# Prompt columns of an attention output projection moved into the sample-attention stage that precedes it

**Profiler page.** The page is one execution under the profiler, slowest core; times in us unless marked ns, Lnnn a source line. Parts: engine busy times, 40 slices in busy tenths (PEclk is TensorE's granted clock), DMA queues, the critical chain, the costliest instruction groups (busy, mean ns, idle before and its releaser), DMA issues. The chain is left out here.

```text
span 1978.2 us, 34736 instructions
## 1 busy us (share of the span) xinstructions
PE 1584.5 (80%) x12711; PEld 1150.1 (58%) x12711; DVE 775.8 (39%) x1818; ACT 518.2 (26%) x1359; POOL 194.5 (10%) x287
## 2 busy tenths in 40 slices
PE   4999987788869688877699978886766689698774
PEld 3888877677747445444587765653433366345442
DVE  1888652356641311111234346665545422211112
ACT  2121582123210212111221116775211111122110
POOL 0111002212110031111200000000000000311110
PEclk8999995888869789999799978998778879799997
DMA  3777764300016779995466450004899838599995
GB/s 127 246 251 255 256 224 181 135 30 5 5 54 239 276 319 423 424 424 244 158 193 206 144 206 1 1 2 170 287 354 356 315 136 325 186 413 424 425 413 170
DMA packets 130922, 445.20 MB, mean 225 GB/s; under 512 B 22033, under 2 KB 27666, under 8 KB 112722
## 3 DMA queue, kind: packets, MB, share of 16 engines
q1 hardware_dynamic: 114562, 423.05, 56.6%
q0 software_dynamic: 11008, 17.89, 2.5%
q10 hardware_dynamic: 5200, 2.23, 0.4%
HBM read 426.97 MB, written 44.42 MB: 238 GB/s over the span
## 5 line engine op out<-in xcount | busy, mean ns | idle before, releaser
L436 PE MATMUL proj_acc<-h_gdn,proj_w 128*128 128x272 f32 x1024 | 238.5, 395 | 13.9 <-DMA proj_w<-in_gdn_w 13.9
L436 PEld LDWEIGHTS proj_acc<-h_gdn,proj_w 128*128 128x128 f32 x1024 | 196.3, 192 | 55.0 <-DMA proj_w<-in_gdn_w 14.4
L2373 PE MATMUL nfront_acc<-mix,nfront_w 128*128 128x272 f32 x640 | 153.3, 400 | 0.0
L2016 PE MATMUL moe_acc<-moe_gu,mix 128*64 128x256 f32 x1024 | 126.3, 409 | 22.5 <-DMA moe_gu<-in_w_gate_up 19.7
L2373 PEld LDWEIGHTS nfront_acc<-mix,nfront_w 128*128 128x128 f32 x640 | 123.8, 194 | 26.4 <-issue 0.4
L2016 PE MATMUL moe_acc<-moe_gu,moe_room 128*64 128x256 f32 x1024 | 116.8, 387 | 13.6 <-issue 13.6
L2016 PEld LDWEIGHTS moe_acc<-moe_gu,mix 128*64 128x64 f32 x1024 | 85.3, 148 | 68.2 <-issue 39.4
L2016 PEld LDWEIGHTS moe_acc<-moe_gu,moe_room 128*64 128x64 f32 x1024 | 81.0, 140 | 54.7 <-issue 25.8
L290 DVE TENSOR_REDUCE first_sums<-proj_raw 128x2560 f32 (+1 forms) x32 | 98.6, 3081 | 29.4 <-DMA proj_raw<-in_cmp_pool 29.4
L290 DVE TENSOR_REDUCE nsa_past_c<-nfront_raw 128x64 f32<-128x2048 f32 x20 | 45.7, 2286 | 122.4 <-DMA nfront_raw<-in_cmp_pool 122.4
L1861 POOL COPY moe_src<-moe_table 128x4 uint32 (+1 forms) x36 | 6.6, 188 | 846.3 <-DVE moe_table L1763 846.3
(11 more groups left out here) (552 smaller groups left out, 2705.2 us busy)
## 6 DMA issues: line engine op xcount, KB each, us to landing
moe_gu<-in_w_gate_up SPq DMA_DIRECT2D x64, 2048.0 KB, 24.2
moe_down<-in_w_down SPq DMA_DIRECT2D x64, 1024.0 KB, 27.1
ring_rest_kv<-in_slc_pool SPq DMA_DIRECT2D x184, 256.0 KB, 5.0
proj_raw<-in_cmp_pool SPq DMA_DIRECT2D x176, 256.0 KB, 3.7
nfront_raw<-in_cmp_pool SPq DMA_DIRECT2D x80, 256.0 KB, 3.4
ring_kv_first<-in_slc_pool SPq DMA_DIRECT2D x72, 256.0 KB, 5.0
proj_w<-in_gdn_w SPq DMA_DIRECT2D x32, 512.0 KB, 4.2
nfront_w<-in_nsa_w SPq DMA_DIRECT2D x20, 512.0 KB, 3.3
```

The lines of the kernel that those rows point to most:

```text
L436: mm = pe.matmul(acc[s][:, a, 0:HALF], w[s][:, k, :], g.hT[:, k, a * HALF:(a + 1) * HALF], start=(k == 0), stop=(k == KT - 1))
L2016: mm = pe.matmul(gu_bank[m][H, 0:FF], ln.xT[:, k, H], w.gu[:, k, m * FF:(m + 1) * FF], start=(k == 0), stop=(k == KT - 1))
L2373: mm = pe.matmul(acc[s][:, a, 0:HALF], w[s][:, k, :], g.hT[:, k, a * HALF:(a + 1) * HALF], start=(k == 0), stop=(k == KT - 1))
```

**Old kernel.**

| what | value |
|---|---|
| time, median of 3 runs | 1974.33 us (1968.22 to 1974.52) |
| profiled execution: its own time / its span | 1980.08 us / 1978.2 us |
| PE busy / weight load / DVE / ACT / POOL | 80% / 58% / 39% / 26% / 10% of the span |
| sample attention, 8 batches | about 1378 to 1601 us of the span |
| moe1, from the first product to the first expert | 1603.6 to 1704.3 us |
| moe1, experts | 1704.3 to about 1954 us |
| PE, DMA share, 1525 to 1550 us | 17.81 of 25 us busy, DMA 0.96 |
| PE, DMA share, 1625 to 1650 us | 25.00 of 25 us busy, DMA 0.62 |
| PE, DMA share, 1750 to 1775 us | 23.15 of 25 us busy, DMA 1.01 |

**Task.**

```python
D_MODEL, SEQ, DEC_BATCH, DEC_SEQ, PAST_LEN = 1024, 512, 8, 4, 4096

# end of the attention of layer 1, for the prompt (T = 512) and for the samples (8 x 4)
y = o.reshape(B, T, NSA_Q_W).astype(xn.dtype) @ w_out        # the second output projection
# x = x + y, then the channel mixer reads rms_norm(x, gain)

def rms_norm(x, gain):
    y = x * lax.rsqrt(jnp.mean(x * x, axis=-1, keepdims=True) + NORM_EPS)
    return y * gain

def hier_moe(xn, w_grp, b_grp, w_exp, b_exp, w_gate, w_up, w_down):
    x2 = xn.reshape(B * T, D)
    grp_prob = softmax(x2 @ w_grp + b_grp)                   # 4 groups
    grp_w, grp_i = lax.top_k(grp_prob, 1)
    exp_logits = (x2 @ w_exp + b_exp).reshape(-1, 4, 8)      # 32 experts
    # the best two experts of the chosen group, weights by softmax
    ...
    h = silu(x2 @ w_gate[e]) * (x2 @ w_up[e])                # 1024 -> 256, each expert
    y = sum_e combine[e] * (h @ w_down[e])
```

**Patch.** In sample attention, TensorE now multiplies one whole tile of the output weight by the 512 prompt columns ahead of batch 0 and after the sums of batches 0 to 6 (8 tiles). After the sums of each batch's chunks it makes that tile's prompt logits and sums of squares; VectorE adds the product to the residual and gathers the logits in a new buffer `g.routed`; ScalarE squares. Each next weight tile is loaded by SyncE in front of a page group, and after the last product 5 tiles are loaded a second time into the prompt columns of `g.mix`. The scores of the compressed branch move into the bank of the sums, so those for batch i + 2 wait for VectorE to have read the sums of batch i. In moe1 only the 32 new columns are multiplied; the remaining 3 weight tiles are loaded at its start into the buffer of the last prefetched expert, whose own weights are loaded after the products. Rows of the prompt are turned and scaled before and between these products. In both layers the store of the rows for the gather is issued from ScalarE's queue, no longer from SyncE's behind the weight loads.

```diff
@@ moe_stage: which buffers hold what @@
+EARLY_WO = 5
+
+
+def parked_wo(g, n):
+
+    if n == EARLY_WO - 1:
+        return g.wo_first[:, :, :].rearrange("p (a b) c -> p a (b c)", a=2)
+    return g.mix[:, 2 * n:2 * n + 2, 0:SEQ]
+
+
+def moe_stage(nc, g, name, layer, gain0, w_d, early):
 
     assert 2 * TOKENS < EMPTY
     NT = TILES + 1
-    n_log = GROUPS + EXPERTS
+    n_log = N_LOG
     SPLIT = 2 * P
     with Stage(nc, name) as st:
         weights = [ExpertWeights(g, st, s, layer) for s in range(2 * MOE_SLOTS)]
...
         rows = [g.wo_first[:, :, :].rearrange("p k c -> p (k c)"), room1[:, 0:D_MODEL]]
+        lane_x = rows[0]
         sq = [room1[:, D_MODEL + s * TOKENS:D_MODEL + (s + 1) * TOKENS] for s in range(2)]
-        squares = st.sb("squares", [P, TOKENS])
+        if early:
+            rows = [room1[:, s * D_MODEL:(s + 1) * D_MODEL] for s in range(2)]
+            sq_new = room1[:, 2 * D_MODEL:2 * D_MODEL + KT * NEW].rearrange("p (m t) -> p m t", t=NEW)
+            last = weights[2 * MOE_SLOTS - 1].gu[:, :, :].rearrange("p k c -> p (k c)")
+            late_wo = [last[:, n * D_MODEL:(n + 1) * D_MODEL].rearrange("p (k c) -> p k c", c=P)
+                       for n in range(KT - EARLY_WO)]
+        else:
+            squares = st.sb("squares", [P, TOKENS])
...
@@ moe_stage, SyncE: loads @@
             def _(sp):
-                sp.dma_start(wo[1], w_d[1]).then_inc(loaded[1], 16)
+                if early:
+                    for n in range(KT - EARLY_WO):
+                        sp.dma_start(late_wo[n], w_d[EARLY_WO + n]).then_inc(loaded[n], 16)
+                else:
+                    sp.dma_start(wo[1], w_d[1]).then_inc(loaded[1], 16)
                 sp.dma_start(router_w[:, :, :], g.d["router_w"][layer]).then_inc(router_in, 16)
                 sp.dma_start(router_b[:, :], g.d["router_b"][layer]).then_inc(router_in, 16)
                 sp.wait_ge(cleared, 1)
                 sp.dma_start(g.d["table"], g.table[:, :, :]).then_inc(emptied, 16)
-                for m in range(2, KT):
-                    sp.wait_ge(multiplied, m - 1)
-                    sp.dma_start(wo[m % 2], w_d[m]).then_inc(loaded[m % 2], 16)
-                    load_piece(sp, m - 2)
-                for n in range(KT - 2, 4 * MOE_SLOTS):
-                    load_piece(sp, n)
-                for t, n in enumerate(rows_of):
-                    sp.wait_ge(rows_out, t + 1)
-                    sp.dma_start(g.d["h_rows"][t * P:t * P + n, :], rows[t % 2][0:n, :]).then_inc(stored[t % 2], 16)
+                pieces = list(range(4 * MOE_SLOTS))
+                if early:
+                    last_slot = [n for n in pieces if n // 4 == MOE_SLOTS - 1 and n % 2]
+                    for n in pieces:
+                        if n not in last_slot:
+                            load_piece(sp, n)
+                    sp.wait_ge(multiplied, KT)
+                    for n in last_slot:
+                        load_piece(sp, n)
+                else:
+                    for m in range(2, KT):
+                        sp.wait_ge(multiplied, m - 1)
+                        sp.dma_start(wo[m % 2], w_d[m]).then_inc(loaded[m % 2], 16)
+                        load_piece(sp, m - 2)
+                    for n in pieces[KT - 2:]:
+                        load_piece(sp, n)
 
...
@@ moe_stage, TensorE @@
                     n = rows_of[t]
-                    pe.wait_ge(added, KT) if t < 2 else pe.wait_ge(rows_out, t - 1)
+                    if t == TILES if early else t < 2:
+                        pe.wait_ge(added, KT)
+                    if t >= 2:
...
+                def wo_new(m, k):
+
+                    if m >= EARLY_WO:
+                        return late_wo[m - EARLY_WO][:, k, :]
+                    return parked_wo(g, m)[:, k // 4, (k % 4) * P:(k % 4 + 1) * P]
+
+                def route_new(m):
+                    pe.wait_ge(added, m + 1)
+                    if m == 0:
+                        pe.wait_ge(folded, 1)
+                    first = pe.matmul(new_logits, g.xT[:, m, SEQ:TOKENS], router_w[:, m, :], start=(m == 0),
+                                      stop=(m == KT - 1))
+                    pe.wait_ge(squared, m + 1)
+                    second = pe.matmul(new_sums, sq_new[:, m, :], g.const("ones")[:, 0:2], start=(m == 0),
+                                       stop=(m == KT - 1))
+                    return first, second
+
+                def by_new():
+                    turn_rows(0)
+                    turn_rows(1)
+                    for m in range(KT):
+                        if m >= EARLY_WO:
+                            pe.wait_ge(loaded[m - EARLY_WO], 16)
+                        if m >= 2:
+                            pe.wait_ge(added, m - 1)
+                        for k in range(KT):
+                            mm = pe.matmul(new_bank[m % 2][:, 0:NEW], wo_new(m, k), src[:, k, SEQ:TOKENS], start=(k == 0),
+                                           stop=(k == KT - 1))
+                        mm.then_inc(multiplied, 1)
+                        if m:
+                            route_new(m - 1)
+                        if m == KT // 2:
+                            turn_rows(2)
+                            turn_rows(3)
+                    first, second = route_new(KT - 1)
+                    first.then_inc(logits_turned, 1)
+                    second.then_inc(summed, 1)
+                    turn_rows(TILES)
+                (by_new if early else by_tile)()
...
@@ moe_stage, ScalarE @@
+                def root(part, n, cols, total):
+                    act.activation(rstd[0:n, cols], total, ACT.Ln, bias=g.eps[0:n, 0:1], scale=1.0 / D_MODEL
+                                   ).then_inc(logged, 1)
+                    act.wait_ge(logged, part + 1)
+                    act.activation(rstd[0:n, cols], rstd[0:n, cols], ACT.Exp, scale=-0.5).then_inc(rooted, 1)
+                    act.wait_ge(rooted, part + 1)
+
+                def square_new(m):
                     act.wait_ge(added, m + 1)
+                    act.activation(sq_new[:, m, :], g.xT[:, m, SEQ:TOKENS], ACT.Square).then_inc(squared, 1)
...
                 def rows_copied(t):
...
                     n = rows_of[t]
                     act.activation(rows[t % 2][0:n, :].rearrange("p (a c) -> p a c", a=2), turned[t % 2][0:n, :, :],
                                    ACT.Copy, scale=rstd[0:n, t:t + 1]).then_inc(rows_out, 1)
-                rows_copied(0)
-                rows_copied(1)
+                    act.wait_ge(rows_out, t + 1)
+                    act.dma_start(g.d["h_rows"][t * P:t * P + n, :], rows[t % 2][0:n, :]).then_inc(stored[t % 2], 16)
+
+                def by_new():
+                    root(0, P, slice(0, TILES),
+                         g.routed[:, TILES * n_log:].rearrange("p (t n) -> p t n", n=2)[:, :, 0])
+                    rows_copied(0)
+                    rows_copied(1)
+                    for m in range(KT):
+                        square_new(m)
+                        if m == KT // 2 - 1:
+                            rows_copied(2)
+                            rows_copied(3)
+                    act.wait_ge(summed, 1)
+                    root(1, NEW, slice(TILES, NT), new_sums[:, 0:1])
+                    rows_copied(4)
+
+                if early:
+                    by_new()
+                else:
+                    by_tile()
+                    rows_copied(0)
+                    rows_copied(1)
                 act.wait_ge(dve_step, at["group logits"])
                 act.activation(e_grp[:, :, :], e_grp[:, :, :], ACT.Exp).then_inc(act_done, 1)
-                rows_copied(2)
-                rows_copied(3)
+                if not early:
+                    rows_copied(2)
+                    rows_copied(3)
                 act.wait_ge(dve_step, at["pair logits"])
                 act.activation(e2[:, :, :], e2[:, :, :], ACT.Exp).then_inc(act_done, 1)
-                rows_copied(4)
+                if not early:
+                    rows_copied(4)
                 act.preload_act_table_set(SILU_SET)
 
                 def copy_x(ln, r):
...
         g.passes = ctx.enter_context(nc.sbuf_tensor(name + "_passes", [1, 1], I32))
-        moe_stage(nc, g, name, layer, gain0, w_out)
+        moe_stage(nc, g, name, layer, gain0, w_out, early=y_out is not None)
         if y_out is not None:
             gather_results_stage(nc, g, name + "_results", y_out)
...
+        with nc.sbuf_tensor("routed", [P, ROUTED], F32) as g.routed:
+            nsa(nc, g)
+            moe(nc, g, "moe1", 1, LN_FFN + KT, g.d["nsa_wo"], g.d["y"])
...
@@ moe @@
-        ps_new, ps_cmp = st.ps("new"), st.ps("cmp")
+        ps_new, ps_wo = st.ps("new"), st.ps("wo")
         ps_turn = [st.ps(f"turn{n}") for n in range(2)]
         ps_out, ps_end = st.ps("out_acc"), st.ps("end")
+        ps_cmp = ps_out[:, P:P + 2 * BLOCKS]
+        router_w = st.sb("router_w", [P, KT, N_LOG])
...
@@ sample_attention_stage @@
```

(175 more changed lines are left out.)

8 lines of the change are left out of this document (6 added, 2 removed).

**After the run.** Run time went up by 2.3%.

The changed kernel took 2014.95 us (median of 4 runs, 2011.34 to 2018.6) against 1971.28 us before (4 runs, 1967.68 to 1974.52). The ratio is 1.0234, 95% interval [1.021, 1.0258]: slower by 44 us, where 1950 us had been forecast. (The median before has a fourth run in it that the table of the first part has not.)

The account below looks back on a forecast made before the run. The prediction took TensorE as the limit in moe1's front and, in sample attention, saw almost full DMA queues with TensorE busy 18.2 of 27 us. 1974 - 55 - 6 + 36 = 1949, rounded to 1950 us, between 1931 and 1970.

Parts of the forecast that it names:

- 55 us saved in the front of the second expert stage: moe1's front: logits 47 us earlier and, with VectorE's stall gone, experts starting about 55 us earlier.
- 6 us saved in the first layer by the stores: First layer, rows stored in the same order: of a 7.7 us stall like moe1's, 6 us counted as gone.
- 36 us paid in sample attention: Sample attention: 25 us for seven longer batches and 11 us for the product ahead of batch 0.
- the growth of a batch: Sample attention: each batch 3.5 us longer than 26.84 us, 25 us for seven.
- the page wait absorbs part: Sample attention: the 2.4 us wait for pages absorbs some of the about 8.5 us of added work.
- The forecast price of the product, 7.2 us: Sample attention: one tile by 512 prompt columns costs 7.2 us, about 8.5 with logits and squares.
- A TensorE that idles less should be granted more clock: Sample attention: TensorE, idling less, should be granted more than 0.82 of its clock.
- The first logits: moe1's front: 64 small products and turned rows take about 23 us, so the logits come 47 us earlier.
- VectorE's 7.7 us stall: moe1's front: VectorE's 7.7 us wait for ScalarE, held up by row stores, was to go.
- the start of the experts does set the end: moe1: the streamed expert weights follow the experts' start, so the full 55 us count as removed.
- The product ahead of batch 0: Sample attention, ahead of batch 0: the first product adds 11 us.

**Why the prediction was wrong.**

The forecast was 1950 us, made up of 55 us saved in the front of the second expert stage, 6 us saved in the first layer by the stores, and 36 us paid in sample attention. Measured were 2015 against 1971 us. The front did save time and sample attention did pay, but all terms were mis-sized: by 43 us in the batches, 17 us in the front, 6 us in the stores, which saved nothing that can be measured, and 2 us ahead of batch 0. Together that is 68 of the 69 us between the forecast change (-25 us) and the measured one (+44 us).

- **Main cause: a whole tile's product stands in line on the loop that each batch goes through, and the waits that it could have filled stay empty.** The step that failed is the growth of a batch, put at 3.5 us and 25 us in all: a batch of sample attention went from 27.6 to 37.3 us (softening to softening, mean of seven), 9.7 us each and 68 us in all. The forecast saw TensorE busy 18 of 27 us and let 8.5 us more work lengthen a batch by 3.5. But the idle 8.8 us are four short waits within a chain: 2.9 us for VectorE behind the compressed scores, 2.4 us for pages ahead of the last scores, 1.75 us for VectorE's maxima and 1.7 us for ScalarE's exponentials, with the sums behind them. A block of work that is put between two links of the chain is added to it whole. The trace shows it: VectorE idles 9.37 us ahead of the maxima of the compressed scores while the product runs, and TensorE then still waits 1.6, 2.4 and 1.7 us for VectorE and ScalarE. It was shown by moving it. With the product's bank emptied earlier a batch took 32.9 us. With the same product cut into four parts besides, three of them at those waits, it took 27.9 us and the kernel 1950.67 us, ratio to the kernel before 0.9903 [0.987, 0.9935]. Work, weight tiles and second loads were the same, so neither the amount of work nor the traffic was what cost 68 us. With seven of the eight matmuls of each tile left out where they stood, a batch took 30.7 us.
- **How the 10.7 us of one batch (26.84 to 37.5 us) add up in the rows.** From the start of the turns to the folded sums 9.85 became 12.83 us (+3.0: logits and squares 1.9 us, the rest slower matmuls); from there to the compressed scores 0.31 became 11.31 us (+11.0: wait for the bank 2.19 us, product 8.80 us); from there to the importance 3.34 became 2.03 us (-1.3, as VectorE had combined the outputs meanwhile); and from there to the next turns 13.34 became 11.35 us (-2.0, with the 2.4 us wait for pages gone). So the forecast that the page wait absorbs part was right, and with the 1.3 us of VectorE's wait it was all that was absorbed. The rows of the kernel before are these: folded sums, compressed scores, importance.

```profile
1540.78 0.38 PE L3176 MATMUL satt_end<-satt_both_sum,nsa_consts 128*128 128x2 f32 x2
1541.09 0.43 PE L3064 MATMUL satt_cmp<-nsa_past_c,nsa_qb 128*32 128x128 f32 x8
1544.43 0.49 PE L3076 MATMUL satt_cmp<-satt_pc,nsa_consts 128*128 128x128 f32 x2 [2.92 <-DVE satt_pc L3262]
```

- **A term that was missing: the wait for the product's bank.** VectorE gathers the logits behind its three combining operations, and the next product writes the same bank. With that one gather moved into an earlier idle time of VectorE the kernel took 1989.77 us, 25 us less than the change. That is 4.4 us for each batch though the wait is 2.2: without the pause the product took 7.11 us, not 8.80. The forecast price of the product, 7.2 us, was that of a TensorE at full clock (1.00 where its rate was read).
- **"A TensorE that idles less should be granted more clock" came true only in small part** as the change stood: 0.82 before, 0.86 after, as each batch still had several pauses. It came true with the product spread: 1.00. The Trainium skill, "TensorE: Matmul & The Clock Gate", section "HAM oscillation — how this bites in real kernels", describes a kernel in which each block of work starts at the low clock again because the engine has waited for data ahead of it. The traces here agree, though the pause is shorter than the waits of that example: the product took 8.80 us at a granted clock of 0.80 behind the 2.2 us pause, and 7.11 us at 1.00 without one.
- **The front of the expert stage gave back 38 us, not 55.** The first logits were forecast after about 23 us and came after 35.5: the small products ran at a granted clock of 0.50 for the first 25 us, 3.6 us for a tile's sixteen records where the rows at a granted clock of 0.95 show 1.97. VectorE's 7.7 us stall did go, though not by the stores: with the stores alone moved it was still 6.9 us. What else differs there is that the change turns and scales the prompt's rows before and between the products. And the first expert's rows took longer to arrive, 9.5 us of TensorE waiting instead of 4.9. Their gather took 7.9 us from issue to landing, 3.3 before; meanwhile the DMA engines were 0.82 busy at 330 GB/s, 0.28 and 70 GB/s before, as the last prefetched expert's weights were issued only at 1711.43 us, behind the products, and took 22 to 25 us to land. The rest of the stage behaved as said: experts and results took 273.9 and 274.3 us, so the start of the experts does set the end.
- **The stores from ScalarE's queue gave nothing by themselves.** 6 us had been counted for the first layer. With the stores alone the kernel took 1969.18 against 1971.23 us, ratio 0.999 [0.9973, 1.0006], and TensorE in the first layer still waited 7.2 us for a row tile whose buffer was being stored (10.4 us before). The stall had been put down to the place in SyncE's queue. From ScalarE's queue the wait was 3 us shorter; in what was left of it the DMA engines were 0.99 busy, with weight loads in flight beside the store. The Trainium skill, "DMA: Bandwidth & Descriptors", section "Issuing engines are not separate DMA queues", says that issuing from several engines saves only the time that it takes to issue. The kernel's time agrees; the wait itself shrank by 3.2 us, more than the 0.33 us of an issue.
- **The product ahead of batch 0** was forecast at 11 us and cost 13.3 us: the product itself took 9.9 us, and TensorE waited 4.8 us for its weight tile.

What stays open: why the small products were granted only half the clock was not tried. That the first expert's rows arrive later because of the weights in flight was read from the trace and not tried either, and so was the reason why VectorE's stall went.

**What to carry to other kernels.**

Idle time of an engine inside a dependency loop is not room for a block of work. Here the block fitted once it was cut into parts about as long as the waits (2.0 us each, for waits of 1.6 to 2.4 us) and issued where those waits are. The whole change cost 44 us with the multiplication as one block after the sums; with it in four parts, and its bank emptied earlier, the change saved 20 us. Before such a block shares a bank with something that another engine reads out, look at where that engine does the reading; one instruction moved was worth 25 us.

**What the runs showed of the hardware that was not expected.**

With a pause of 2.2 us ahead of it the product took 8.80 us at a granted clock of 0.80, without it 7.11 us at 1.00, so that the pause cost nearly twice its length. And TensorE was busy 25.39 of 25.40 us at the start of the expert stage and was nevertheless granted 0.50 of its clock, 1.2 of 2.4 GHz, throughout: it came there after a pause of 3.6 us and issued products with 32 columns and turns of rows. In the run with the product spread, the first two of these small products took 2.15 and 1.95 us (granted clock 0.92) and, after a wait of 0.9 us, the following ones 3.6 us again (0.50). In the kernel before, the wide products behind a pause of 3.3 us there took 10.5 us for the first tile (0.71) and 7.5 to 7.6 us for the following ones (1.00).
